# Encoder trunk: a second early expert-weight chunk, later gathering of the further token groups, x loaded in tiles, and identity transposes in TensorE's waits

**Trace summary.** One profiled execution on the slowest core, in us unless ns is written; L12 is line 12 of the kernel. 1 busy time (PEld: TensorE's weight loads), 2 busy tenths in 40 slices (PEclk: granted clock), 3 DMA queues, 4 the chain that ended last, 5 costly groups with the idle time before them and its releaser, 6 DMA issues.

```text
span 736.0 us, 8985 instructions
## 1 busy us (share of the span) xinstructions
PE 680.1 (92%) x3322; PEld 455.6 (62%) x3322; DVE 366.8 (50%) x735; ACT 155.2 (21%) x371; POOL 38.4 (5%) x35
## 2 busy tenths in 40 slices
PE   1999998999999999989879999899999999998985
PEld 0677787888746864434336878788875686443432
DVE  2211355768668874255262031867664387525525
ACT  1202241322102242111131112223210224201111
POOL 1000030002011000000000001200200000000000
PEclk9999999999999999999999999999999999999999
DMA  8999332689798977999999253367899437799994
GB/s 262 370 345 401 147 122 106 229 342 356 293 399 329 385 281 263 405 402 394 390 366 389 98 201 115 115 228 285 348 349 407 153 116 226 240 405 401 394 389 174
DMA packets 81607, 213.81 MB, mean 290 GB/s; under 512 B 7374, under 2 KB 16660, under 8 KB 76440
## 3 DMA queue, kind: packets, MB, share of 16 engines
q1 hardware_dynamic: 78432, 211.57, 76.9%
q10 hardware_dynamic: 3128, 1.63, 0.9%
HBM read 212.13 MB, written 1.05 MB: 290 GB/s over the span
## 4 chain that ended last, share of the span: by engine, by line
PE 69%; DMA 10%; DVE 8%; SPq 7%; issue 2%; ACT 2%; POOL 1%; DVEq 0%; ACTq 0%; POOLq 0%
PE psum L1817 25%; PE psum L2232 9%; SPq L630 6%; DMA ring<-in_w_e_up 4%; DMA ring<-in_w_ada 4%; PE psum L1893 4%; PE psum L2083 4%; PE psum L2147 4%; PE psum L1767 4%; PE psum L2096 3%; PE psum L2261 3%; PE psum L2042 2%; PE psum L1938 2%; DVE work L1363 2%; PE psum L2274 2%
## 5 line engine op out<-in xcount | busy, mean ns | idle before, releaser
L1817 PE MATMUL psum<-hT,ring 128*128 128x256 f32 x768 | 170.4, 380 | 0.0
L1817 PEld LDWEIGHTS psum<-hT,ring 128*128 128x128 f32 x768 | 146.3, 191 | 20.8 <-issue 0.8
L2232 PE MATMUL psum<-ring,work 128*32 128x512 f32 (+2 forms) x480 | 96.2, 614 | 11.9 <-DMA ring<-in_w_e_up 11.8
L2232 PEld LDWEIGHTS psum<-ring,work 128*32 128x32 f32 (+2 forms) x480 | 31.5, 132 | 73.4 <-issue 65.1
L1817 PE MATMUL psum<-work,ring 128*128 128x256 f32 x256 | 56.2, 380 | 1.9 <-DVE work L1347 1.1
L2083 PE MATMUL psum<-ring,work 128*128 128x512 f32 (+1 forms) x160 | 56.2, 508 | 1.4 <-DMA ring<-in_w_o 1.4
L1767 PE MATMUL psum<-ident,work 128*128 128x128 f32 (+3 forms) x266 | 40.5, 283 | 15.4 <-DVE work L1335 3.6
L1817 PEld LDWEIGHTS psum<-work,ring 128*128 128x128 f32 x256 | 48.4, 190 | 10.1 <-DVE work L1347 2.0
L2261 PE MATMUL psum<-ring,work 128*32 128x512 f32 (+2 forms) x256 | 51.3, 597 | 2.1 <-ACT work L1043 1.1
L1767 PEld LDWEIGHTS psum<-ident,work 128*128 128x128 f32 (+3 forms) x266 | 30.5, 141 | 35.2 <-issue 16.5
L1363 DVE SCALAR_TENSOR_TENSOR work<-ring,c_act,work 128x2048 f32<-128x2048 f32 x21 | 49.6, 2361 | 2.3 <-DMA ring<-in_w_ada 2.0
(11 more groups left out here) (246 smaller groups left out, 751.6 us busy)
## 6 DMA issues: line engine op xcount, KB each, us to landing
ring<-in_w_ada SPq DMA_DIRECT2D x20, 2048.0 KB, 9.2
ring<-in_w_in SPq DMA_DIRECT2D x12, 2048.0 KB, 10.9
ring<-in_w_e_down SPq DMA_DIRECT2D x16, 1024.0 KB, 12.9
ring<-in_w_e_gate SPq DMA_DIRECT2D x64, 256.0 KB, 6.5
ring<-in_w_e_up SPq DMA_DIRECT2D x64, 256.0 KB, 7.2
ring<-in_w_e_down SPq DMA_DIRECT2D x32, 512.0 KB, 11.7
ring<-in_w_e_gate SPq DMA_DIRECT2D x28, 512.0 KB, 9.6
ring<-in_w_e_up SPq DMA_DIRECT2D x28, 512.0 KB, 10.7
```

What stands on the lines that cost most here:

```text
L1817: ins = nc.tensor.matmul(psum[:, b, m * S:(m + 1) * S], w[:, q, a + m * P:a + (m + 1) * P], src[:, q, :], start=q == 0, stop=q == k - 1)
L2232: ins = nc.tensor.matmul(psum[k * width:(k + 1) * width, 4 + i % 2, :] .rearrange("p (g n) -> p g n", g=2), hE[:, q, i * P + k * width:i * ...
```

**Starting point.**

| | us |
|---|---|
| median of 3 runs | 738.78 |
| lowest, highest | 737.6, 741.21 |
| the profiled execution's own time | 737.78 |
| its span in the profile | 736.0 |

**Task.**

```python
D_MODEL = 1024; SEQ = 256; DEPTH = 2; N_HEADS = 8
N_EXPERTS = 16; TOP_K = 2; D_EXPERT = 256; D_SHARED = 256

def moe(h, w_router, b_router, w_e_gate, w_e_up, w_e_down, w_s_gate, w_s_up, w_s_down):
    ...  # grouped top-2 choice; combine: (token, expert) weights
    a = jax.nn.silu(jnp.einsum('bsd,edf->bsef', h, w_e_gate)) * jnp.einsum('bsd,edf->bsef', h, w_e_up)
    a = a * combine.astype(h.dtype)[..., None]
    routed = jnp.einsum('bsef,efd->bsd', a, w_e_down)
    shared = (jax.nn.silu(h @ w_s_gate) * (h @ w_s_up)) @ w_s_down
    return routed + shared

def reference(x, c, positions, ...):
    for l in range(DEPTH):
        mod = jax.nn.silu(c) @ w_ada[l] + b_ada[l]
        sh1, sc1, gt1, sh2, sc2, gt2 = jnp.split(mod[:, None, :], 6, axis=-1)
        h = rmsnorm(x, g_mix[l]) * (1 + sc1) + sh1
        x = x + gt1 * mixer(h, positions, ...)
        h = rmsnorm(x, g_ffn[l]) * (1 + sc2) + sh2
        x = x + gt2 * moe(h, ...)
    return x
```

**Modification.** It has five parts. (1) The second half of pass 0's gate and up weights leaves the ring and gets a buffer of its own, in memory that the mixer has finished with; it is issued ahead of the shared expert's weights, once the merged branches are ready. (2) The gathered tokens are kept in three tensors, one for each group, and gathering groups 1 and 2 and turning the token weights move behind pass 1's gate and up products and pass 0's down product; ScalarE and VectorE take the new order. (3) x is loaded in two tiles with a semaphore each, SyncE no longer waits for c first, x is turned ahead of the first modulation products, and the loads of the later biases are issued later. (4) TensorE transposes the identity matrix into a bank that is not in use: 12 and 5 times at the boundary of the layers, 12 and 6 times in each layer around q and k's norm, and 4 and 6 times in each layer's last addition. (5) Buffers and banks move to make room. The core of the diff:

```diff
...
                  (0, BANK + BANK // 2, BANK // 2, 0))
-    TURN_BANKS = (5, 6, 7, 6)
+    TURN_BANKS = (4, 5, 4, 5)
     F_LOADED = 10 * 16
...
         combT_weighted = w_lat[:, 0:PASSES * S].rearrange("p (j s) -> p j s", j=PASSES)
-        hE = part(9224, C, COLS)
+        hE_groups = [part(9224 + C * P * a, C, (b - a) * P) for a, b in GATHER]
         r_small = part(3840, 12, T * E)
...
-        early = part(5128, CHUNK)
+
+        early = (part(5128, CHUNK), part(12296, CHUNK))
...
         slot_loaded = [signal(f"slot{i}_loaded") for i in range(RING)]
-        early_loaded = signal("early_weights_loaded", 16 * 4)
-        x_loaded = signal("x_loaded")
+        early_loaded = [signal(f"early_weights{i}_loaded", 16 * 4) for i in range(2)]
+        x_loaded = [signal(f"x_tile{t}_loaded") for t in range(T)]
         c_loaded = signal("c_loaded")
...
             n = PASS_EXPERTS[i]
-            for part_no in range(1 if i == 0 else 0, n):
+            for part_no in range(n if i else 0):
                 chunk(("gu", l, i, part_no), gate_up_pieces(l, i, part_no), gu_psum(l, FIRST[i] + part_no + 1))
...
         EARLY_BEFORE = lambda l: ("wo0", l)
+        EARLY_TOO_BEFORE = lambda l: ("shared", l)
...
+        def gathered(q, a, n):
+
+            g = [i for i in range(3) if GATHER[i][0] * P <= a < GATHER[i][1] * P][0]
+            a -= GATHER[g][0] * P
+            return hE_groups[g][:, q, a:a + n]
+
...
-
-            sp.wait_ge(c_loaded.sem, 16)
...
                 if n == 0:
-                    sp.dma_start(x_sb[:, :, :], x[0].rearrange("(t p) d -> p t d", p=P)).then_inc(x_loaded.sem, 16)
+                    for t in range(T):
+                        sp.dma_start(x_sb[:, t, :], x[0, t * P:(t + 1) * P, :]).then_inc(x_loaded[t].sem, 16)
                 for l in range(L):
...
                         sp.wait_ge(*qkT_psum(l, NH))
-                        load(early, gate_up_pieces(l, 0, 0), early_loaded)
+                        load(early[0], gate_up_pieces(l, 0, 0), early_loaded[0])
+                    if n == number[EARLY_TOO_BEFORE(l)]:
+
+                        sp.wait_ge(*merged_ready(l, 4))
+                        load(early[1], gate_up_pieces(l, 0, 1), early_loaded[1])
                 if n >= RING:
...
-            act.wait_ge(x_loaded.sem, 16)
             for row in range(T):
+                act.wait_ge(x_loaded[row].sem, 16)
                 square(row, 0, D, 0).then_inc(first_squares.sem, 1)
-            load_bias(1)
-            load_bias(2)
...
                 first_block(i)
+            load_bias(1)
+            load_bias(2)
...
                             .then_inc(tanh_ready.sem, 1)
-                    if i < 2:
-                        for n in range((i + 1) * C, (i + 2) * C, 2):
-                            modulate_gathered(n, n % 4)
-                    if i == 0:
-                        read_turned()
-                    elif i == 5:
+                    if i == 5:
                         act.wait_ge(*extras_ready(l))
...
                             .then_inc(aT_ready.sem, 1)
+                        if i == 1:
+                            for n in range(C, 2 * C, 2):
+                                modulate_gathered(n, n % 4)
+                            read_turned()
+                            for n in range(2 * C, 3 * C, 2):
+                                modulate_gathered(n, n % 4)
                         copy_high(i - 1)
...
+            def keep_busy(n, bank):
+
+                for _ in range(n):
+                    turn(psum[:, bank, 0:P], ident[:, :])
+
...
-            first_products(0)
+            turn_x(0, 0, [0])
             pe.wait_ge(params_loaded.sem, 16 * 6)
...
             ins.then_inc(cols_psum.sem, 1)
-            turn_x(0, 0, [0])
+            turn_x(0, 0, [1])
+            first_products(0)
             pe.wait_ge(*pick_ready(0))
             first_columns(0)
-            turn_x(0, 0, [1])
             for i in range(4):
...
                 if l:
+                    keep_busy(12, 5)
+                    pe.wait_ge(*moe_added(l - 1, T))
+                    keep_busy(5, 5)
                     turn_x(l, 0)
...
                 gate_unit(10)
+                pe.wait_ge(*qkv_copied(l, 3))
+                keep_busy(12, 7)
                 pe.wait_ge(*qk_ready(l, T))
...
                 turn_qk(0)
+                keep_busy(6, 7)
                 for h in range(NH):
...
                     if i == 1:
-                        pe.wait_ge(*weights_read(l, 1))
+                        pe.wait_ge(*hE_dve(l, C // 2))
+                        pe.wait_ge(*hE_act(l, C // 2))
                     elif i >= 2:
...
                     for part_no in range(n):
-                        if i == 0 and part_no == 0:
-                            pe.wait_ge(*early_loaded(l, 16 * 4))
-                            w = early
+                        if i == 0:
+                            pe.wait_ge(*early_loaded[part_no](l, 16 * 4))
+                            w = early[part_no]
                         else:
...
                     for half in range(2):
+                        if i == STEPS - 1:
+                            keep_busy(6 if half else 4, 5)
                         pe.wait_ge(*y_high_ready(l, 2 * i + half + 1))
...
                         gate_up(i)
-                    if i == 0:
-                        gather_rest(1)
-                        turn_weighted()
-                    elif i == 1:
-                        gather_rest(2)
-                        pe.wait_ge(*weights_read(l, 4))
                     if 1 <= i <= STEPS:
                         turn_act(i - 1)
+                    if i == 1:
+                        gather_rest(1, range(2))
                     if i == 2:
...
                         down(i - 1)
+                    if i == 1:
+                        gather_rest(1, range(2, C))
+                        turn_weighted()
+                        gather_rest(2)
+                        pe.wait_ge(*weights_read(l, 4))
...
```

More of the change, by code:

```diff
@@ L208, in part @@
                                **{k: s for k, s in zip(names, shape)})
-        xn = part(10760, T, D)
+        xn = part(9224, T, D)
         merged = part(0, C, S)
@@ L229, in trunk @@
         unused = part(16904, T, QR + KR)
-        x_squared = part(14856, T, D)
+        x_squared = (part(16392, D), part(11272, D))
         angle = part(11784, 3, T, 2, HALF)
@@ L259, in trunk @@
         router_out = part(17672, S)
-        x_masked = part(9224 + C // 2 * COLS, T, D)
+        x_masked = w_lat[:, 0:T * D].rearrange("p (t d) -> p t d", t=T)
         x_low = over("x_low", work_address(0), [P, T, D])
@@ L778, in square @@
                 at = slice(first, first + width)
-                return nc.scalar.activation(x_squared[:, row, at], x_sb[:, row, at], ACT.Square,
+                return nc.scalar.activation(x_squared[row][:, at], x_sb[:, row, at], ACT.Square,
                                             accum_out=sumsq[:, row, k:k + 1])
@@ L837, in first_block @@
                                      scale=gain[:, 0, 0, 2 * i:2 * i + 1]).then_inc(first_hT_act.sem, 1)
+            for b in range(1, 4):
+                act.wait_ge(*xnT_ready(0, 1 if b == 1 else 3))
+                nc.scalar.activation(hT[:, 2 * b, :], psum[:, 2 + b // 2, b % 2 * S:(b % 2 + 1) * S], ACT.Identity) \
+                    .then_inc(first_raw.sem, 1)
             first_row_copy(0)
-            act.wait_ge(*xnT_ready(0, 1))
             first_block(0)
[L842 to L845, removed]
             first_row_copy(1)
@@ L1000, in modulate_gathered @@
                     act.wait_ge(*gather_psum(l, n + 1))
-                    nc.scalar.activation(hE[:, q, at], psum[:, bank, 0:at.stop - at.start], ACT.Identity,
+                    nc.scalar.activation(hE_groups[g][:, q, :], psum[:, bank, 0:at.stop - at.start], ACT.Identity,
                                          bias=sh_of(l, 1)[:, q:q + 1],
@@ L1051, in _ @@
                             for q in range(0, C, 2):
-                                ins = nc.scalar.activation(hE[:, q, 0:P],
+                                ins = nc.scalar.activation(gathered(q, 0, P),
                                                            psum[:, 4 + q % 2, (q // 2) * P:(q // 2 + 1) * P],
@@ L1223, in _ @@
                 mean_square(mean_sq[:, t:t + 1], sumsq[:, t, 0:1], D).then_inc(ms_ready.sem, 1)
-            for t in range(T):
                 norm_tile(0, t + 1, t)
@@ L1231, in _ @@
             ve.wait_ge(*cols_ready(0))
+            for b in range(1, 4):
+                ve.wait_ge(*xnT_ready(0, 2 if b == 1 else 4))
+                nc.vector.tensor_copy(hT[:, 2 * b + 1, :], psum[:, 4 + b // 2, b % 2 * S:(b % 2 + 1) * S]) \
+                    .then_inc(first_raw_dve.sem, 1)
             first_modulation(0)
-            ve.wait_ge(*xnT_ready(0, 2))
             first_block(0)
[L1235 to L1238, removed]
             first_modulation(1)
```

(24 more changed lines are left out.)

**Effect.** The edit saved 1.0% of the run time.

The change makes the kernel about 1% faster: 733.53 us against 739.84 us (medians of 6 runs each), ratio 0.9899 with a 95% interval of 0.9878 to 0.992. The quotient of the two medians is 0.9915, 6.3 us; the ratio of 0.9899, to which the interval belongs, would be 7.5 us. The prediction had 723.5 us and a range of 716 to 732. The profiled execution took 734.79 us with a span of 732.9 us. It is the slowest of its six runs, and that of before, with 737.78 us, is one of the fastest of its own, so the two traces differ by 3.1 us where the medians differ by 6.3 us. Each kernel has one trace, and executions of one kernel differ too: the six of the changed kernel have spans from 729.2 to 732.9 us, at mean granted clocks from 0.993 down to 0.984. A difference of 1 or 2 us between two traces is therefore no more than a hint.

The account below looks back on a forecast made before the run. The prediction took the weight stream to set the pace in each layer's expert stage. It summed 738.8 - 10 (expert stage) - 3 (opening) + 1.5 (turns' cost) - 3 (clock) as 723.3 us and predicted 723.5, range 716 to 732.

Parts of the forecast that it names:

- the opening: Kernel start: turning x inside TensorE's 12.8 us weight wait saves 1.9 us, loads not waiting for c about 1: 3 us.
- The early chunk: Each layer's expert stage: 2.1 MB out of the ring, 5.3 us at 395 GB/s; stage gains 5 us per layer, 10 in all.
- the rare other side: Expert stages: late gathers return the 10 us, early chunk only displaces loads, all 73 turns cost: 743.8 us; slower, chance 0.04.
- The new order of the expert stage: Each layer's expert stage: pass 1's products ahead of the gathers free slots sooner; counted within the 10 us for both layers.
- The identity transposes: Layer boundary and similar waits: 73 turns cost 1.5 us, nearly all inside waits; keeping TensorE occupied returns about 3 us.

**Why the prediction was wrong: right in its direction, the gain under half of the forecast.**

The change was forecast to save 15.3 us and saved 6.3 us (733.53 against 739.84 us, ratio 0.9899, interval 0.9878 to 0.992), 1.5 us outside the range. The main cause of the measured gain is the opening, and the main cause of the shortfall is the second early chunk of expert weights. The kernel before with the opening's change alone has ratio 0.9907 (0.9877 to 0.9937), about as much as the whole change; the changed kernel with the chunk back in the ring of five weight slots has 0.9825 (0.9793 to 0.9858), and with the chunk issued behind the shared expert's weights 0.9831 (0.9792 to 0.9869). The sum of the forecast was also added up 1 us too low: 738.8 - 10 - 3 + 1.5 - 3 is 724.3 us, not 723.3.

**The early chunk, forecast at 5.3 us in each layer (10 us with the order): the step that failed.** I priced it by its transfer, 2.1 MB at 395 GB/s, because the weight stream limits the late part of the stage and stands idle early in it. But between the two lies a gate: the ring is full before pass 2 has used its first chunk, with the buffer or without it. In layer 1 the changed kernel issues its last load ahead of the gate at 627.88 us and the next at 642.20 us; with the chunk back in the ring these are 624.18 and 638.28 us, and in both the next load comes 37.7 us behind the first expert gather. Bytes moved ahead of that gate only add idle time at it (DMA share 0.75 over the last 14 us ahead of the next issue, against 0.90 with the chunk in the ring). The kernels with and without the buffer have ratios 0.9831 and 0.9825, so the chunk, forecast at over 10 us in two layers, is worth nothing that can be told from noise.

**The chunk's place in the queue: missing from the sum.** I noted that the stream is idle early in the expert stage, but not that in layer 0 the chunk is issued where it is full (DMA share 1.02 to 1.03 from 200 to 240 us) and ahead of weights that TensorE needs first. The shared expert's up weights then hold the chain for 9.14 us, and layer 0's first expert gather starts at 255.74 us against 252.04 us with the chunk behind them. Moving it there takes the ratio from 0.9899 to 0.9831, 5.0 us. The prediction named this ("the early chunk only displaces other loads") only as the rare other side. The order shows in the landings: the chunk's loads are issued from 206.37 us on and land some 20 us later, and the shared up weights, issued from 225.01 us on, land 8.6 us behind their issue where it is 5.6 us with the chunk behind them. The Trainium skill, page "DMA: Bandwidth & Descriptors", section "Queues, rings and completion order", says that each DMA engine consumes its descriptors in ring order; the trace agrees, with the shared weights landing only behind the chunk.

**The new order of the expert stage, part of the same 10 us: right in kind, small in size.** With the groups' gathers back ahead of the first down products, where the kernel before had them, the ratio is 0.9936 (0.9912 to 0.9961), which makes the order worth 0.37%, about 2.7 us for both layers, with intervals that just overlap. In layer 1, from the first expert gather to the end, the old order takes 129.4 us in the mean of three traces and the new one 127.6 us in the mean of four, but the two traces that differ in the order alone are only 0.4 us apart there. Pass 2 itself does not start sooner: 35.7 us behind the first gather after, 34.8 us before, since its tokens still have to be gathered and VectorE now gates the shared down weights for 2.3 us inside that wait. What the traces do show is that pass 1's down weights are already in the ring when the stream goes on (issued at 627.88 us, and at 641.52 us before). Gathering group 2 behind pass 2's products brought that start 4.7 us forward and the ratio to 0.9865 (0.9834 to 0.9896, which overlaps with the change's interval), so the start of pass 2 does set when the stream goes on, but it is worth less than it moves.

**The opening, forecast at 3 us: the mechanism held, the size was too low.** The first modulation weights are issued at 1.69 us and not at 2.81 us, and x is turned before their products and not between them. The first projection starts 4.0 us earlier (19.73 against 23.73 us), but its first sixteen products take 5.38 us and not 3.72 us, at a granted clock of 0.84 where it was 1.00 (20 to 30 us), so that 2.3 us are left at the last products of the first projections. Alone, the opening's change measured 6.9 us (4.7 to 9.1 by the interval). The profile explains 4.0 us of it up to layer 0's experts (255.72 against 251.76 us): 2.5 us from the opening and the rest with a granted clock of 1.00 instead of 0.97 and 0.95 around q and k's norm. The rest of the 6.9 us is not located. The trace of before is a short execution of its kernel, with a span of 736.0 us at a mean granted clock of 0.989; its twenty executions beside the later experiments have 737.9 to 744.7 us at 0.978 to 0.987, so the traces show less than the medians. The parts of the opening's change were not run one by one.

**The identity transposes, forecast at -1.5 + 3 us: net about right, place half wrong.** Without them the ratio is 0.9912 (0.988 to 0.9945), 1.0 us and inside the noise. The traces give them 1.8 us over layer 0's expert stage and the boundary, with the clock 1.00 where it is 0.86 without them, and take 0.9 us back in layer 1's expert stage. Around q and k's norm they return nothing, as the clock is full there without them. The Trainium skill, page "TensorE: Matmul & The Clock Gate", section "What's actually happening", says that throttling is the default and activity releases it; the boundary agrees with that. Around the norm the wait alone does not settle it: in the trace of before the same wait of 1.8 us stands beside a granted clock of 0.97 in layer 0 and of 1.00 in layer 1, and without the transposes a wait of 1.9 us stands beside 1.00.

What the traces say in sum: 2.3 us from the opening, 1.7 us by the clock behind it, 4.0 us lost at the shared weights, 2.2 us won in layer 0's expert stage and the boundary, and 0.9 us in layer 1's, together the 3.1 us between the spans. Layer 1 gave least, and the clock has a part in it: it fell to 0.83 over the last waits (700 to 720 us), where the trace of before had 1.00, and the sixteen products at 707.06 us took 3.64 us against 1.97 us before. By the ratios the parts are 6.9 us for the opening, 2.7 for the order, 1.0 for the transposes and -5.0 for the chunk, 5.6 us in all against the measured 6.3 us, each with some 2 to 4 us of noise.

**What to carry to other kernels.**

A transfer moved into idle time is worth its length only if nothing between that time and the bound stretch can absorb it: look for the moment at which the ring is full and see what frees the next slot, because bytes ahead of that gate are free and worth nothing. Before an extra load goes into a queue that is served in order, look at the stage in which it is issued in every layer, and put it behind whatever the compute engine needs first; here a change of one line in that place was worth 5.0 us, where the whole change saved 6.3 us. Price a change to an early wait by tracing it to the end of the program, and price clock effects by a run, since they appear and vanish with small shifts in time.

**What the runs showed of the hardware.**

Loads of gate and up weights of 256 KB each moved at different rates with the DMA engines about equally busy by their share. In the changed kernel, while pass 2's chunks load, and with pass 6's chunks:

```profile
610.00:620.00 10.00, 10.00 (x48) 3.30 (x46) 5.85 (x15) 0.38 (x1) 0.00 (x0) 1.00 1.00 336
620.00:630.00 10.00, 10.00 (x51) 5.47 (x48) 2.14 (x4) 2.09 (x4) 0.00 (x0) 1.00 0.99 322
...
690.00:700.00 10.00, 10.00 (x44) 4.63 (x46) 4.45 (x9) 1.99 (x5) 0.00 (x0) 1.00 1.05 386
```

That is 322 to 336 GB/s against 386 GB/s. The loads landed some 6 us behind their issue in the first stretch and 8 to 9 us in the second, where down weights in loads of 512 KB and 1 MB were issued among them; why the rates differ was not tested. A price for a transfer taken from the one stretch is some 15% off in the other.

The granted clock of one stretch changed between kernels whose work there is identical: 0.97 and 0.95 over 100 to 140 us in the trace of before, 1.00 with only the opening changed, over 60 us earlier, and 1.00 for the same work in layer 1 of the trace of before. It also changed between executions of one kernel: the six of the changed kernel run from a mean of 0.993 with a span of 729.2 us to 0.984 with 732.9 us.
